# Two gate projections of an mLSTM in two column groups of the tensor array

**Profile.** One profiled execution on the slowest core, in us unless ns is written; L12 is line 12 of the kernel. 1 busy time (PEld: TensorE's weight loads), 2 busy tenths in 40 slices (PEclk: granted clock), 3 DMA queues, 4 the chain that ended last, 5 costly groups with the idle time before them and its releaser, 6 DMA issues.

```text
span 3101.6 us, 31531 instructions
## 1 busy us (share of the span) xinstructions
PE 2559.7 (83%) x12099; PEld 1489.3 (48%) x12099; DVE 653.4 (21%) x1486; ACT 587.8 (19%) x1215; POOL 215.2 (7%) x361
## 2 busy tenths in 40 slices
PE   7989879789999994877777759887889985777775
PEld 3553445444444443444444436645558873444443
DVE  1233341542011113000000033333242112000002
ACT  3232201453000002111111122320252011111111
POOL 5000000000000000111111100000000001111111
PEclk9989999799999996999999979999999997999997
DMA  8101102012555412999999932220212437999994
GB/s 255 55 28 48 41 1 79 3 41 83 210 195 203 156 41 90 419 419 420 421 420 420 419 123 68 66 64 27 55 41 93 152 102 284 419 419 419 420 420 163
DMA packets 191782, 605.05 MB, mean 195 GB/s; under 512 B 24074, under 2 KB 129096, under 8 KB 133840
## 3 DMA queue, kind: packets, MB, share of 16 engines
q1 hardware_dynamic: 176528, 580.07, 48.4%
q0 software_dynamic: 14336, 20.68, 1.9%
q10 hardware_dynamic: 832, 3.15, 0.3%
HBM read 605.91 MB, written 21.50 MB: 202 GB/s over the span
## 4 chain that ended last, share of the span: by engine, by line
PE 53%; DMA 29%; DVE 8%; ACT 4%; DVEq 2%; issue 2%; ACTq 2%; POOL 1%; POOLq 0%; SPq 0%
DMA arena<-in_moe_w_up_dram 28%; PE banks L1422 16%; PE banks L559 13%; PE banks L1725 4%; PE banks L561 4%; PE banks L1467 3%; PE banks L643 1%; DVE small L1076 1%; ACTq L1047 1%; ACT arena L1045 1%; PE banks L829 1%; PE banks L678 1%; PE banks L1360 1%; PE banks L1361 1%; PE banks L807 1%
## 5 line engine op out<-in xcount | busy, mean ns | idle before, releaser
L1725 PE MATMUL banks<-arena,Y 128*64 128x256 f32 x4224 | 495.4, 388 | 181.2 <-DMA arena<-in_moe_w_up_dram 101.1
L1725 PEld LDWEIGHTS banks<-arena,Y 128*64 128x64 f32 x4224 | 310.7, 139 | 392.4 <-DMA arena<-in_moe_w_up_dram 129.8
L559 PE MATMUL banks<-hT,arena 128*128 128x512 f32 (+1 forms) x1216 | 444.8, 522 | 27.4 <-ACTq L357 13.2
L559 PEld LDWEIGHTS banks<-hT,arena 128*128 128x128 f32 x1216 | 231.4, 193 | 227.0 <-issue 199.5
L1422 PE MATMUL banks<-hT,arena 128*128 128x512 f32 (+1 forms) x1024 | 337.0, 487 | 0.4 <-ACTq L357 0.4
L1422 PEld LDWEIGHTS banks<-hT,arena 128*128 128x128 f32 x1024 | 193.2, 190 | 140.8 <-issue 127.7
L1740 PE MATMUL banks<-arena,scr 128*64 128x512 f32 x1056 | 241.1, 597 | 11.8 <-ACT scr L1758 11.1
L1422 PE MATMUL banks<-Y,arena 128*128 128x512 f32 (+1 forms) x512 | 170.3, 486 | 0.0
L1769 DVE TENSOR_TENSOR scr<-scr,banks 128x256 f32<-128x256 f32 x66 | 27.8, 421 | 648.6 <-PE banks L1725 648.6
L1740 PEld LDWEIGHTS banks<-arena,scr 128*64 128x64 f32 x1056 | 80.4, 136 | 126.8 <-issue 104.1
L1422 PEld LDWEIGHTS banks<-Y,arena 128*128 128x128 f32 x512 | 97.3, 190 | 67.8 <-issue 61.2
(11 more groups left out here) (309 smaller groups left out, 2464.5 us busy)
## 6 DMA issues: line engine op xcount, KB each, us to landing
arena<-in_moe_w_gate_dram SPq DMA_DIRECT2D x66, 2048.0 KB, 27.3
arena<-in_moe_w_up_dram SPq DMA_DIRECT2D x66, 2048.0 KB, 27.5
arena<-in_moe_w_down_dram SPq DMA_DIRECT2D x66, 2048.0 KB, 27.5
arena<-in_w_in_dram SPq DMA_DIRECT2D x76, 1024.0 KB, 5.2
arena<-in_w_ada_dram SPq DMA_DIRECT2D x48, 1024.0 KB, 6.5
arena<-in_w_branch_dram SPq DMA_DIRECT2D x32, 512.0 KB, 3.4
arena<-in_w_out_dram SPq DMA_DIRECT2D x8, 1024.0 KB, 5.1
arena<-moe_outputs POOLq DMA_DIRECT2D x6, 1024.0 KB, 7.2
```

Source lines behind the costliest of these rows:

```text
L559: last = pe.matmul(bank[:, t["t0"]:], w, hT[:, k, t["t0"]:], start=(k == 0), stop=(k == KT - 1))
L1725: last = pe.matmul(ps[2 + j][BLK * q:BLK * q + BLK, 0:256], x, wexp(h, j)[:, k, 256 * q:256 * q + 256], start=(k == 0), stop=(k == KT - 1))
```

**Starting point.**

| | us |
|---|---|
| median of 3 runs | 3103.74 |
| range of the runs | 3100.96 to 3109.78 |
| profiled execution | 3103.47 |
| its span | 3101.6 |

**Reference program.**

```python
h1 = modulate(rmsnorm(xs, norm1_g[l]), mod[0], mod[1])          # 1024 features a token
p = split_cols(h1 @ w_in[l])                                    # p[3], p[4], p[5]: mLSTM qkv, o, gates
...
gates = g.reshape(b, t, 2, 2, MLSTM_HEADS) + gate_b             # (direction, input | forget, head)
log_i = gates[:, :, direction, 0]
log_f = jax.nn.log_sigmoid(gates[:, :, direction, 1])
h, st = mlstm_scan(q, k, v, log_i, log_f, state)                # forward, and backward on flipped tokens
```

**Modification.** The loop over the 8 feature tiles is now the outer one. In each step the input gates' matmul goes to partitions 0 to 7 of bank 6 and the forget gates' to partitions 32 to 39 of the same bank, thus to two 32-column groups of the array. The vector engine reads the forget logits from those partitions. The operands, the number of matmuls and their sizes are the same.

```diff
         def tensor_gates(pe, L):
-            for kind in range(2):
-                for k in range(KT):
-                    last = pe.matmul(ps[6 + kind][0:8, :], gw[:, L, k, kind, :, :].rearrange("p d h -> p (d h)"),
+
+            for k in range(KT):
+                for kind in range(2):
+                    last = pe.matmul(ps[6][32 * kind:32 * kind + 8, :],
+                                     gw[:, L, k, kind, :, :].rearrange("p d h -> p (d h)"),
                                      hT[:, k, :], start=(k == 0), stop=(k == KT - 1))
             last.then_inc(sig("gates_projected"), 1)
             yield
...
             dve.tensor_scalar(gt[LI], ps[6][0:8, :], gb[:, L, 0:1], None, ALU.add)
-            dve.tensor_scalar(gt[LF], ps[7][0:8, :], gb[:, L, 1:2], None, ALU.add)
+            dve.tensor_scalar(gt[LF], ps[6][32:40, :], gb[:, L, 1:2], None, ALU.add)
```

**After the run.** Change in run time: -0.53%.

| | before | after |
|---|---|---|
| median, us | 3106.22 | 3090.60 |
| range, us (6 runs each) | 3100.96 to 3109.78 | 3089.75 to 3095.51 |
| profiled execution, us | 3103.47 | 3089.75 |
| its span, us | 3101.6 | 3087.9 |

The ratio after to before is 0.9947, with a 95% interval of 0.9927 to 0.9966: the change makes the kernel 0.34 to 0.73% faster, 15.6 us by the medians and 13.7 us by the two spans. The ratios here are estimated from all runs and are not the quotient of the two medians. The mean granted clock of TensorE is 0.944 in both profiled executions.

A forecast was written before the change was run, and what follows sets the result against it. The prediction took TensorE to bound the changed stage, its gate matmuls lying on the chain of waits in both layers. Saving 6.9 us a layer, 13.8 in all, gave 3103.7 - 13.8 = 3089.9 us, predicted as 3090, range 3081 to 3099 us.

The forecast's parts named there:

- the step of 0.43 us: Modulation's matmuls: loads come in bursts of four, 0.43 us apart, so four column groups do four records in the time of one.
- 16 x 0.43 = 6.9 us: Gate matmuls of each layer: two column groups do two records at a time, 32 records in 6.9 us instead of 13.83.
- all 6.9 us of each layer: Gate matmuls, followed without a wait by the next projection tiles: the 6.9 us saved per layer lies wholly on the chain.
- 13.8 forecast: Both layers' gate matmuls together: 13.8 us saved in all, with nothing added in loads, matmuls or vector reads.
- the forecast of 3089.9 us: Whole kernel: 3103.7 - 13.8 = 3089.9 us, 0.44% less; faster by over 0.3% had chance 0.76.
- The gate rows: Vector engine's gate rows, worked out beside the later projection tiles: they only start earlier, and no saving was counted.
- The clock as a rival: First layer's projection: slow-clock stretch longer by some 115 records, ending at 3114 us; slower by over 0.3% had chance 0.04.

**Why the prediction was right.**

**The cause.** The kernel got faster because the 32 matmul records of each layer's gate logits take 6.97 instead of 13.83 us on the path that sets the end: two column groups work at once. Both halves of that are shown. With input and forget matmuls in turns but in one column group, the chain held 13.83 us of gates and the kernel took 3108.42 us against 3108.68 before. With the change kept and TensorE given 6.86 us of unread matmuls a layer, it took 3107.25 us: the gain was gone. The shared bank is no part of the cause: with the forget gates in a bank of their own, the gates took 6.97 us and the kernel 3094.91 us.

**How far two groups overlap.** The prediction took the step of 0.43 us from the modulation's matmuls, where four narrow operands are loaded in each step, and concluded that two groups do two records a step: 16 x 0.43 = 6.9 us. Measured: 6.97 us in both layers, with two loads in each step after the first. A narrow stationary operand doesn't shorten a matmul of 512 columns (0.43 us a record with 8 stationary columns, and 27.48 / 64 = 0.43 with the projection's 128); it only leaves room beside it. How the turns have to be taken the prediction didn't ask: it had the overlap right for turns one by one, and other orders give less, as said further down.

**What lies on the chain.** The prediction put all 6.9 us of each layer on it, since the next projection tiles followed without a wait. Measured: they still follow without one, in the same 24.37 us, and TensorE's wait for the experts' weight stream stayed (101.1 us before, 101.3 after). So 2 x 6.86 = 13.7 us was to be had, against 13.8 forecast; the medians differ by 15.6 us and the interval of the ratio allows 10.6 to 22.7. Two agreements are closer than the method earns. The two spans differ by 13.7 us because +1.80 and -1.71 us in the other stages happened to cancel. And the forecast of 3089.9 us started from 3103.7, the median of three runs; from the 3106.22 us of all six it would have been 3092.4, against 3090.60 measured.

**The gate rows.** The vector engine takes up the input logits at 110.92 us instead of 117.83. The prediction gave this no value. The kernel with eight unread matmuls behind the gates shows none either: there the vector engine took them up 0.16 us after the gates' 6.97 us had ended, and the time was that of before.

**The clock as a rival.** The way to a slower kernel was to be a longer stretch at the lower clock. It didn't get longer: in the first layer the 16 projection records that begin at the lower clock (a granted clock of 0.50, the 1.2 GHz level, from 238.8 to 244.0 us before) took 9.70 us (mean granted clock 0.73 from 232.7 to 242.5 us) instead of 10.13 (0.70 from 238.8 to 249.0), and in the second 5.10 instead of 5.13. The mean granted clock of the execution was 0.944 before and after.

The clock does move single executions. The 35 runs of the kernel before lie between 3098.32 and 3120.01 us, at mean granted clocks between 0.938 and 0.947, and a straight line of 2.4 us for each 0.001 leaves only 1.6 us of scatter. This is a correlation; no run changed the clock alone. Read against that line, as an estimate, the other kernels of the same session lie lower by 0.6 us (turns but one group, standard error 0.4), 3.7 us (two groups but one kind after the other, 0.7), 1.1 us (the unread matmuls added, 0.5) and 14.5 us (two groups in two banks, 0.3). The gate rows of their chains say 0, 3.4, 0 and 13.7. A gain of 0.4% is read from several runs, better still at equal clock, and from the rows of the stage, not from one span.

**What to carry to other kernels.**

Where several matmuls have few stationary columns and many moving ones, give each its own column group and let them take turns. With two groups the stretch fell from 13.83 to 6.97 us, and turns of one or two float32 matmuls were equally good there. The group alone isn't enough, nor are the turns: with two groups but all of one kind first, 12.12 of 13.83 us were left, and with turns inside one group all of it. Before such a change, look for the next instructions of the tensor engine behind the stretch: only where they start at once, as here, does the time come off the end.

**What the runs showed of the hardware.**

A matmul record can start while earlier ones of another column group haven't. The records don't say which group they are in, but two of one group never started together (with turns inside one group, the 32 records took 32 steps of 0.43 us, 13.83 us), so where two start the second belongs to the other group. By the steps, with two groups and all of one group's 16 records first, the second group began with the 13th, hence its first record, the 17th in the program, started in the step of the 13th and before the 14th to 16th. That reach of four records gives 28 steps of 0.43 us = 12.0 us for one block each (12.12 measured), 20 steps = 8.6 us for turns in blocks of eight records (8.71), and 16 steps = 6.9 us for blocks of four (6.97). That it is a reach counted in records is an inference from these three orders: four records are also two float32 matmuls, and 1.7 us, and no run tells these apart. What in the engine sets the reach stays open.

The Trainium skill, "TensorE: Matmul & The Clock Gate", section "The mechanism", says that matmuls keep the program's order at start and at end, and that weight loads are pulled ahead of matmuls in flight. These runs differ: with strict order, the one place where the groups meet when one kind follows the other could have saved one step of 0.43 us, and 1.71 us were saved. The measurement decides here.
